# Last two product groups of the second token half by quarters, final norm by pairs of blocks, last stores from two queues

### Which function is being tuned?

```python
def _rms_norm(x, g):
    xf = x.astype(F32)
    y = xf * lax.rsqrt(jnp.mean(xf * xf, axis=-1, keepdims=True) + EPS)
    return (y * g.astype(F32)).astype(x.dtype)

def _layer(x, mod, ...):
    ...                                   # four token mixers, output projection, gated residual
    h = _rms_norm(x, g_norm2) * (1.0 + sc2) + sh2
    gt, up = jnp.split(h @ w_ffn_in, 2, axis=-1)
    x = x + ga2 * ((jax.nn.silu(gt) * up) @ w_ffn_out)
    return x, s_new

for l in range(DEPTH):                    # DEPTH = 2, D_MODEL = 1024, D_FF = 2816
    xc, s_new = _layer(xc, ...)
y = _rms_norm(x, g_final)
```

### What does the change do?

Blocks 6 and 7 of the second half's feed-forward output in the last layer are computed by quarters of 256 tokens: block 6 and 7 of the first quarter, then block 6 and 7 of the second. The sums of squares, the roots, the final multiplications and the stores of the second half also go by quarters. ScalarE multiplies `xT` by the final gain in place, after squaring it, and VectorE multiplies two blocks of a quarter by the root in one instruction. Each store carries two blocks of a quarter; for the second quarter two of the four stores are issued from ScalarE's queue.

```diff
-                for ct in range(8):
+                for ct in range(QFROM if l and half else 8):          # QFROM = 6
...
+        def pe_stats_q(e, q):
+            pst = solo.take(e, 'stats', 2, 0, 1, q)
+            for kt in (0, 2, 4, 5, 6, 7):
...
+                ins = e.matmul(pst[:, 0:256], lhsT=ones_bf[:], rhs=sqb[:, kt, QS[q]], start=(kt == 0), stop=(kt == 7))
+            ins.then_inc(solo.full.mark('stats', 2, 0, 1, q), 1)
+
+        def pe_last(e):
+            for q in range(2):
+                for ct in range(QFROM, 8):
...
+                    pst = big.take(e, 'ffo', 1, 1, ct, q)
+                    for j in range(22):
+                        ins = e.matmul(pst[:, 0:256], lhsT=wv[:, j, :], rhs=act[:, j, QT[q]], start=(j == 0), stop=(j == 21))
+                    ins.then_inc(big.full.mark('ffo', 1, 1, ct, q), 1)
+                    if (ct, q) == (QFROM, 1):
+                        pe_stats_q(e, 0)
+            pe_stats_q(e, 1)
...
-            pe_stats(e, 2, 0, 1)
+            pe_last(e)
...
-                act_sq(e, l + 1, 0, 1, kt)
+                if l == 0 or kt < QFROM:
+                    act_sq(e, l + 1, 0, 1, kt)
+                if l and kt < QFROM:
+                    e.activation(out=xT[:, kt, HS[1]], in_=xT[:, kt, HS[1]], func=AF.Copy, scale=spc('gF', kt)).then_inc(
+                        x_scaled.mark(kt), 1)
+        def store_q(e, kt, q):
+            e.wait_ge(x_final_q.sem, x_final_q.at(kt, q))
+            sig = y_out if q == 0 or kt % 4 == 0 else y_out_act
+            e.dma_start(out=d_y.rearrange("(kt p) t -> p kt t", p=128)[:, kt:kt + 2, QT[q]], in_=xT[:, kt:kt + 2, QT[q]]).then_inc(
+                sig.mark(1, kt, q), 16)
+        def act_sq_q(e, kt, q):
+            e.wait_ge(big.by_dve.sem, big.by_dve.at('ffo', 1, 1, kt, q))
+            e.activation(out=sqb[:, kt, QS[q]], in_=xT[:, kt, QT[q]], func=AF.Square).then_inc(sq_done.mark(2, 0, 1, kt, q), 1)
+            e.activation(out=xT[:, kt, QT[q]], in_=xT[:, kt, QT[q]], func=AF.Copy, scale=spc('gF', kt)).then_inc(
+                x_scaled.mark(kt, q), 1)
+        def act_rs_q(e, q):
...                                        # Ln and Exp as before, of 256 tokens
-            act_rs(e, 2, 0, 1)
+            for q in range(2):
+                for kt in range(QFROM, 8):
+                    act_sq_q(e, kt, q)
+                act_rs_q(e, q)
+            store_q(e, 2, 1)
+            store_q(e, 6, 1)
+        def dve_residual_q(e, ct, q):
...                                        # as dve_residual, of 256 tokens
+        def dve_final_q(e, q, *kts):
+            for kt in kts:
...
+                e.tensor_tensor(out=xT[:, kt:kt + 2, QT[q]], in0=xT[:, kt:kt + 2, QT[q]],
+                                in1=rs_n[:, 1, QS[q]].unsqueeze(1).to_broadcast([128, 2, 256]), op=ALU.mult).then_inc(
+                    x_final_q.mark(kt, q), 1)
+        def dve_last(e):
+            dve_pairs(e, 2, 0, 1, 0, 2)
+            for ct in range(QFROM, 8):
+                dve_residual_q(e, ct, 0)
+            dve_residual_q(e, QFROM, 1)
+            dve_final_q(e, 0, 0, 2)
+            dve_residual_q(e, 7, 1)
+            dve_final_q(e, 0, 4, 6)
+            dve_final_q(e, 1, 0, 2, 4, 6)
...
-            for kt in range(8):
-                dve_final(e, 1, kt)
+            dve_last(e)
...
+            for q in range(2):
+                for kt in range(0, 8, 4 if q else 2):
+                    store_q(e, kt, q)
```

More of the change, by code:

```diff
@@ L32 @@
 POOL_W = (2, 4, 8, 16)
+QFROM = 6
 class Sig:
@@ L276, in _emit @@
         HS = [slice(0, 512), slice(512, 1024)]
+        QT = [slice(512, 768), slice(768, 1024)]
+        QS = [slice(0, 256), slice(256, 512)]
         def SP(name):
@@ L365, in _emit @@
         y_out = Sig(prog, "y_out", 16)
+        y_out_act = Sig(prog, "y_out_act", 16)
         silu_done = Sig(prog, "silu_done")
@@ L382, in _emit @@
         hs_done = Sig(prog, "hs_done")
+        x_scaled = Sig(prog, "x_scaled")
         const_set = Sig(prog, "const_set")
@@ L402, in _emit @@
         x_final = Sig(prog, "x_final")
+        x_final_q = Sig(prog, "x_final_q")
         pool_step = Sig(prog, "pool_step")
@@ L772, in pe_ffn @@
                         pe_stats(e, l + 1, 0, 0)
+        def pe_stats_q(e, q):
+            pst = solo.take(e, 'stats', 2, 0, 1, q)
+            for kt in (0, 2, 4, 5, 6, 7):
+                if kt < 4:
+                    e.wait_ge(sq_pair.sem, sq_pair.at(2, 0, 1, kt))
+                elif kt < QFROM:
+                    e.wait_ge(sq_done.sem, sq_done.at(2, 0, 1, kt))
+                else:
+                    e.wait_ge(sq_done.sem, sq_done.at(2, 0, 1, kt, q))
+                ins = e.matmul(pst[:, 0:256], lhsT=ones_bf[:], rhs=sqb[:, kt, QS[q]], start=(kt == 0), stop=(kt == 7))
[3 more added lines that the diff above has]
+                for ct in range(QFROM, 8):
+                    wv = wview(('ffo', 1, 1, ct))
+                    if q == 0:
+                        e.wait_ge(*w_here(('ffo', 1, 1, ct)))
+                    pst = big.take(e, 'ffo', 1, 1, ct, q)
[5 more added lines that the diff above has]
+            pe_stats_q(e, 1)
         @blk.tensor
@@ L1041, in act_ffn @@
                     act_shift(e, 1, 0, 0, kt)
-                act_sq(e, l + 1, 0, 1, kt)
+                if l == 0 or kt < QFROM:
[14 more added lines that the diff above has]
+        def act_rs_q(e, q):
+            e.wait_ge(solo.full.sem, solo.full.at('stats', 2, 0, 1, q))
+            e.activation(out=rs_n[:, 1, QS[q]], in_=solo.of('stats', 2, 0, 1, q)[:, 0:256], func=AF.Ln, bias=EPS, scale=1.0).then_inc(
+                solo.by_act.mark('stats', 2, 0, 1, q), 1)
+            e.wait_ge(solo.by_act.sem, solo.by_act.at('stats', 2, 0, 1, q))
+            e.activation(out=rs_n[:, 1, QS[q]], in_=rs_n[:, 1, QS[q]], func=AF.Exp, scale=-0.5).then_inc(rs_done.mark(2, 0, 1, q), 1)
         @blk.scalar
@@ L1108, in dve_final @@
                                    op0=ALU.mult, op1=ALU.mult).then_inc(x_final.mark(half, kt), 1)
+        def dve_residual_q(e, ct, q):
+            e.wait_ge(big.full.sem, big.full.at('ffo', 1, 1, ct, q))
+            e.scalar_tensor_tensor(out=xT[:, ct, QT[q]], in0=big.of('ffo', 1, 1, ct, q)[:, 0:256], scalar=mod_l[1][:, 40 + ct:41 + ct],
+                                   in1=xT[:, ct, QT[q]], op0=ALU.mult, op1=ALU.add).then_inc(big.by_dve.mark('ffo', 1, 1, ct, q), 1)
+        def dve_final_q(e, q, *kts):
+            for kt in kts:
+                if kt == 0:
+                    e.wait_ge(rs_done.sem, rs_done.at(2, 0, 1, q))
+                key = (kt + 1, q) if kt + 1 >= QFROM else (kt + 1,)
+                e.wait_ge(x_scaled.sem, x_scaled.at(*key))
+                e.tensor_tensor(out=xT[:, kt:kt + 2, QT[q]], in0=xT[:, kt:kt + 2, QT[q]],
[10 more added lines that the diff above has]
+            dve_final_q(e, 1, 0, 2, 4, 6)
         def dve_decay(e, l):
@@ L1335, in dve_ffn @@
             dve_pairs(e, l + 1, 0, 0, 6)
-            for ct in range(8):
+            for ct in range(QFROM if l else 8):
                 dve_residual(e, l, 1, ct, 'ffo', 40)
-                if ct in (6, 7):
-                    dve_pairs(e, l + 1, 0, 1, *((0, 2) if ct == 6 else (4, 6)))
+                if l == 0 and ct in (6, 7):
+                    dve_pairs(e, 1, 0, 1, *((0, 2) if ct == 6 else (4, 6)))
                 for kt in {1: (0, 1), 2: (2, 3), 3: (4, 5), 4: (6, 7)}.get(ct, ()):
@@ L1477, in sync @@
             yTd = d_y.rearrange("(kt p) t -> p kt t", p=128)
[L1478 to L1481, removed]
+            for kt in range(8):
+                e.wait_ge(x_final.sem, x_final.at(0, kt))
+                e.dma_start(out=yTd[:, kt, HS[0]], in_=xT[:, kt, HS[0]]).then_inc(y_out.mark(0, kt), 16)
+            for q in range(2):
+                for kt in range(0, 8, 4 if q else 2):
+                    store_q(e, kt, q)
             e.wait_ge(st_out.sem, st_out.at(DEPTH - 1))
-            e.wait_ge(y_out.sem, y_out.at(1, 7))
+            e.wait_ge(y_out.sem, y_out.at(1, 4, 1))
+            e.wait_ge(y_out_act.sem, y_out_act.at(1, 6, 1))
     return nc
```

### What does the profiler show before the change?

The page is one execution under the profiler, slowest core; times in us unless marked ns, Lnnn a source line. Parts: engine busy times, 40 slices in busy tenths (PEclk is TensorE's granted clock), DMA queues, the critical chain, the costliest instruction groups (busy, mean ns, idle before and its releaser), DMA issues.

```text
span 858.8 us, 14196 instructions; the slowest of 8 cores (846.9 to 858.8 us)
## 1 busy us (share of the span) xinstructions
PE 776.2 (90%) x5184; PEld 357.9 (42%) x5184; DVE 343.5 (40%) x577; ACT 305.7 (36%) x525; POOL 111.4 (13%) x140
## 2 busy tenths in 40 slices
PE   1157999879999999999999999989999999999994
PEld 0022445534444444444444444544444444444441
DVE  3155455756722222222235636675731221111143
ACT  3235236666721111132134336577731111111211
POOL 1010170310000100101110043310000000001100
PEclk9997999989999999999999999999999999999998
DMA  8979495597638987559989182676439352329993
GB/s 192 159 202 159 74 155 117 93 158 152 108 61 156 166 155 141 94 106 148 154 140 173 14 141 50 125 124 123 76 73 180 66 98 51 67 42 151 146 214 116
DMA packets 33538, 105.68 MB, mean 123 GB/s; under 512 B 2240, under 2 KB 2752, under 8 KB 33216
## 3 DMA queue, kind: packets, MB, share of 16 engines
q0 software_dynamic: 27712, 92.22, 64.3%
q1 hardware_dynamic: 5760, 12.55, 4.2%
HBM read 191.72 MB, written 5.24 MB: 229 GB/s over the span
## 4 chain that ended last, share of the span: by engine, by line
PE 78%; DMA 11%; DVE 4%; issue 3%; ACT 2%; POOL 1%; SPq 1%; DVEq 0%; ACTq 0%; POOLq 0%
PE ps L457 46%; PE ps L769 18%; PE ps L734 4%; PE ps L510 3%; DMA xT_sb<-xT 3%; DMA wring<-w_ada 3%; DMA wring<-w_wo 2%; DMA wring<-w_vv 1%; DMA wring<-w_rq 1%; PE ps L583 1%; DVE ntmp L1101 1%; PE ps L438 1%; PE ps L464 1%; PE ps L446 1%; DVE xT_sb L1313 1%
## 5 line engine op out<-in xcount | busy, mean ns | idle before, releaser
L457 PE MATMUL ps<-hT,wring 128*128 128x512 bf16 x1984 | 445.8, 381 | 10.4 <-DMA wring<-w_rk 7.3
L457 PEld LDWEIGHTS ps<-hT,wring 128*128 128x128 bf16 x1984 | 191.8, 98 | 245.6 <-issue 21.4
L769 PE MATMUL ps<-arena,wring 128*128 128x512 bf16 x704 | 152.6, 379 | 0.0
L1323 DVE TENSOR_TENSOR arena<-ps,arena 128x512 bf16<-128x512 f32 x88 | 60.9, 692 | 229.3 <-PE ps L457 228.4
L1029 ACT ACTIVATE arena<-ps 128x512 f32<-128x512 f32 x88 | 52.6, 598 | 237.5 <-PE ps L457 237.4
L769 PEld LDWEIGHTS ps<-arena,wring 128*128 128x128 bf16 x704 | 68.9, 98 | 83.0
L1313 DVE SCALAR_TENSOR_TENSOR xT_sb<-ps,mod,xT_sb 128x512 f32<-128x512 f32 x64 | 48.0, 750 | 136.4 <-PE ps L769 109.9
L808 ACT ACTIVATE sqb<-xT_sb 128x512 bf16<-128x512 f32 x80 | 47.1, 622 | 119.0 <-DVE xT_sb L1313 110.4
L734 PE MATMUL ps<-yTm,wring 128*128 128x512 bf16 x256 | 60.2, 390 | 5.2 <-DMA wring<-w_wo 4.5
L826 ACT ACTIVATE hT<-ntmp,mod 128x512 bf16<-128x512 f32 x64 | 43.1, 712 | 31.0 <-DVE ntmp L1101 30.5
L1398 POOL DMA_DIRECT2D wring<-w_ffi x22 | 15.7, 714 | 286.4 <-PE ps L438 218.8
(11 more groups left out here) (136 smaller groups left out, 534.7 us busy)
## 6 DMA issues: line engine op xcount, KB each, us to landing
wring<-w_ada POOLq DMA_DIRECT2D x24, 1024.0 KB, 14.9
wring<-w_ffi POOLq DMA_DIRECT2D x22, 1024.0 KB, 9.9
wring<-w_ffo POOLq DMA_DIRECT2D x32, 704.0 KB, 8.4
wring<-w_dg POOLq DMA_DIRECT2D x4, 1088.0 KB, 14.6
xT_sb<-xT SPq DMA_DIRECT2D x16, 256.0 KB, 12.4
wring<-w_wo POOLq DMA_DIRECT2D x4, 1024.0 KB, 15.0
yT<-xT_sb SPq DMA_DIRECT2D x16, 256.0 KB, 3.5
wring<-w_rk POOLq DMA_DIRECT2D x2, 1024.0 KB, 21.0
```

Source lines behind the costliest of these rows:

```text
L457: ins = e.matmul(pst[:], lhsT=wv_kt(kt), rhs=hT[:, kt, HS[half]], start=(kt == 0), stop=(kt == 7))
L769: ins = e.matmul(pst[:], lhsT=wv[:, j, :], rhs=act[:, j, HS[half]], start=(j == 0), stop=(j == 21))
L1323: e.tensor_tensor(out=act[:, j, HS[half]], in0=big.of('Up', l, j, half)[:], in1=sgt[:, n % 2, :], op=ALU.mult).then_inc(big.by_dve.mark('U ...
```

### What were the times without the change?

| | |
|---|---|
| Time, median of 3 runs | 858.09 us (857.74 to 858.34) |
| The profiled execution's own time | 860.33 us, its slowest core's span 858.8 us |
| Spans of the 8 cores | 846.9 to 858.8 us, granted TensorE clock 0.985 to 0.992 |
| TensorE matmul busy | 776.2 us, 90% of the span |
| VectorE, ScalarE, GpSimd busy | 343.5, 305.7, 111.4 us |
| Chain that ended last | TensorE 78%, DMA 11%, VectorE 4%, ScalarE 2% |
| Stretch 812.9 to 846.2 us | TensorE busy 33.30 us, granted clock 1.00, DMA share 0.75 |
| Stretch 846.2 to 855.8 us | TensorE 1.16, VectorE 6.90, ScalarE 1.95 us busy, DMA share 0.40 |

### What did the forecast say?

The prediction took the kernel's end as bound first by TensorE, then by a serial chain, a 12.6 us tail; 4.2 - 0.65 - 0.2 - 0.5 - 0.15 = 2.7 us off gave 855.4 us, range 854.0 to 857.2.

### Faster or slower?

About level: a run takes 0.33% less time than it did.

| | before | after |
|---|---|---|
| Median of the first comparison | 857.36 us | 854.16 us |
| Ratio after to before, 95% interval | | 0.9967 (0.9959 to 0.9975) |
| Ratio in a second comparison | | 0.994 (0.9921 to 0.9959) |
| The profiled execution's own time | 860.33 us | 853.41 us |
| Span of its slowest core | 858.8 us (core 1) | 851.8 us (core 0) |

The first ratio is 0.0033 x 857.36 = 2.8 us less (2.1 to 3.5), the second, beside a before of 859.97 us, 0.006 x 859.97 = 5.2 us less (3.5 to 6.8). Medians are of all runs; the ratios leave disturbed runs out. The medians alone differ by 857.36 - 854.16 = 3.2 us in the first comparison and by 859.97 - 856.1 = 3.9 us in the second.

What follows compares the result with a forecast made beforehand.

Steps and rivals of the forecast that it cites:

- Serial chain: Tail from the last residual through square, statistics, Ln, Exp and final multiplications to the last store: about 4.2 us saved.
- narrower steps: In the tail, residual, square, Ln and Exp on 256 tokens in place of 512: about 1.0 us saved together.
- the pair sum: Step between square and the last matmul with ones; with its handover it leaves the chain, some 0.55 us saved.
- the multiplications: Final multiplications behind the last root: four of about 0.68 us stay, 2.7 us in place of 5.39.
- More work on TensorE: Ahead of the tail: six statistics matmuls, about 0.65 us, and 88 narrow product matmuls for 44, about 0.2 us lost.
- The rival by which weight loads would show: Narrow matmuls expose weight loads, 3.5 us over 88, and stores land 1.5 us later: about 860; chance of slower 0.06.
- The first quarter's multiplications holding the last residual: Before the tail, the first quarter's final multiplications may hold the last residual back by 0.15 us.
- Later landing of the stores: At the end of the span, stores with rows of half the length and two issuers land later: 0.5 us allowed.

### Why was the prediction right, and where its terms were off?

The forecast was 2.7 us less than before, 855.4; the first comparison measured 2.8 us less (2.1 to 3.5), a median of 854.16, and a second one 5.2 less (3.5 to 6.8). The main cause of the gain is the split of the last two product groups, and with them of the final norm, by 256 tokens: half of the final multiplications run ahead of the last root, and the steps that remain in the serial chain are narrower. With the groups, statistics and roots put back to 512 tokens and everything else left as changed, the time was 859.31 us beside 859.97 before, a ratio of 0.9991 (0.998 to 1.0002). From the last residual that both kernels add in the same way, that of block 5, to the end of the span, that kernel took 21.7 us, the changed one 18.3 on its slowest core, the kernel before 22.0.

- **Serial chain, forecast 4.2 us saved, right.** The forecast took about 1.0 us from narrower steps, 0.55 from the pair sum and 2.7 from the multiplications. Measured: from the last residual to the first multiplication behind the last root 4.10 us became 2.57, and the multiplications 5.39 became 2.50, 4.4 us together. With groups and roots back at 512 tokens the first of these was 3.64 us, so the lost pair sum gave about 0.46 and the narrower steps 1.07. The multiplications came out under the forecast 2.7, since it took the old instruction's 0.674 us for 512 elements and the new one took 0.625.
- **More work on TensorE, forecast 0.85 us, right.** The stretch up to the last residual grew from 9.50 to 10.26 us where nothing else held it. The 88 matmuls of 256 columns ran at 0.1092 us each at a granted clock of 1.00, beside 0.216 for 512 columns, and six statistics matmuls took 0.67 us. The rival by which weight loads would show at 0.04 us in each matmul fell with that pace. The Trainium skill, "TensorE: Matmul & The Clock Gate", section "Back-to-back issue gap", gives an isolated gap of N / 2.4 + 2.5 ns, by which the estimate is 109 ns for 256 columns and 216 for 512. This trace agrees with both, but not with the 131 ns that the same section gives as sustained for 512 columns.
- **The first quarter's multiplications holding the last residual, forecast 0.15 us, too much.** They end at 843.70 us and the residual starts at 843.76, when its product is just done: no hold that can be seen. With sixteen separate multiplications by gain and root in place of eight merged ones, they took 1.67 us for 1.29 and held it 0.25 us.
- **Later landing of the stores, forecast 0.5 us, measured none.** The step mis-sized is the allowance "0.5 us for a later landing", made for rows of half the length and two issuers. The data did stop later, about 2.25 us behind the last multiplication instead of 1.8. But the span ended about 0.7 us after them where it had been about 1.25, so the stretch was 2.97 us for 3.03. With all last stores from one queue the 1.25 us returned and the stretch was 3.5 us: the second queue gave back what the later stop cost. That stop is not due to shorter rows alone: with gain and root multiplied together, which makes a store ready every 0.81 us for 0.625, rows as short stopped about 1.8 us behind the last multiplication. A store every 0.625 us asks for 419 GB/s, and rows of 1 KB went out at 324 to 365, so the last stores queue.
- **A wait that the forecast did not see.** The weights of block 7 are wanted one quarter group, 2.4 us, after block 6 begins, and not one whole group of 4.75. On 11 of 16 cores of the changed kernel's two profiles the stretch up to the last residual was over 10.26 us, up to 12.10; with block 7 multiplied by block 6's weights it was 10.26 on all eight, and with whole groups 9.49 to 9.50 on all eight. The slowest core of either profile carried 0 and 0.13 us of it, so it cost little here.

By the trace the change takes 3.72 us off the slowest core's end. That lies between the two measured differences, 2.8 and 5.2 us, outside the first one's interval and inside the second's, and near what the medians alone differ by, 3.2 and 3.9. That the forecast met the first difference to 0.1 us is therefore luck in part; the second one's interval leaves 2.7 out. The step of the forecast that held its number at 2.7 was the sum of two allowances, 0.5 and 0.15 us, that did not come due, with 0.3 us from a chain that saved a little more and work on TensorE that cost a little less than forecast. Why the two comparisons differ was not settled. The part ahead of block 5 is the likely reason: the slowest cores of two profiles of the changed kernel reached block 5's residual at 833.50 and 836.98 us, a difference about as large as the gain.

The merged multiplication and the second queue are smaller parts, read from the traces; the times don't tell either from the changed kernel. On cores without a wait for weights the time from block 5's residual to the end of the span was 18.84 to 18.92 us with the gain put back into the multiplication, about 0.55 above the changed kernel, and 18.83 to 18.86 with one queue, about 0.5 above.

### What carries over to other kernels?

Where a kernel ends in a serial chain of norm and stores behind its last products, split the last products by tokens, not only the norm: the first part's norm then runs under the second part's products, and only narrow steps are left behind the last one. Before splitting, look when the weights of each group land: a narrower first part wants the next group's weights earlier, and a ring that was just in time becomes late on some cores. Cheaper instructions ahead of stores pay only as far as the stores keep up.

### What did the runs show of the hardware?

- Stores from SBUF kept the 16 DMA engines full (share 1.0) at 373 to 389 GB/s with rows of 2 KB, one block of 512 tokens, and at 324 to 365 GB/s with rows of 1 KB, two blocks of 256 tokens, 256 KB per store in both. At 0.625 us per store, 262,144 bytes are 419 GB/s, more than either rate, so the last stores queue: merged multiplications saved 0.75 us on VectorE and the last landing grew by about 0.4 us. The queue grows with the number of stores: the data stopped about 1.8 us behind the last multiplication with a store every 0.81 us, 2.25 with four stores 0.625 us apart, and 2.9 with eight stores 0.61 us apart.
- From the last data on the DMA engines to the end of the span it was about 1.25 us when one queue issued all last stores and 0.7 to 0.8 when the last ones came from two. Why is open; no run isolates it. The rate was no higher from two queues. The Trainium skill, "DMA: Bandwidth & Descriptors", section "Queues, rings and completion order", says that the queues of SyncE and ScalarE are rings on the same 16 engines and not engines of their own; the like rates here agree.
- On VectorE in f32, back to back, a multiplication of 512 elements took 0.625 us as tensor_tensor and 5.39 / 8 = 0.674 as scalar_tensor_tensor, and a scalar_tensor_tensor of 256 elements 3.25 / 8 = 0.41: two of the narrow ones cost a fifth more than one wide one.
